# Fewer expert rows beside prompt half B's chains, more beside the blocks of the table

**Trace summary.** The page is one execution under the profiler, slowest core; times in us unless marked ns, Lnnn a source line. Parts: engine busy times, 40 slices in busy tenths (PEclk is TensorE's granted clock), DMA queues, the critical chain, the costliest instruction groups (busy, mean ns, idle before and its releaser), DMA issues.

```text
span 4662.5 us, 61529 instructions
## 1 busy us (share of the span) xinstructions
PE 4116.3 (88%) x23624; PEld 3587.9 (77%) x23624; DVE 3098.0 (66%) x4546; ACT 916.1 (20%) x1325; POOL 1309.7 (28%) x822
## 2 busy tenths in 40 slices
PE   7999999999899999999886788999999999577555
PEld 7999999999789887887775677887888888353222
DVE  7434344435557557887678786797788357688776
ACT  4334433324333321110000000000000004000100
POOL 0000000000000013444345233343345231467665
PEclk9999999999899999999998798999999999787777
DMA  5555678766356469999999799999899897999998
GB/s 215 197 205 190 220 282 294 274 242 206 124 206 234 164 265 410 414 393 404 423 388 404 314 405 408 393 423 414 354 414 423 357 364 277 412 406 399 422 421 356
DMA packets 303262, 1528.97 MB, mean 328 GB/s; under 512 B 36394, under 2 KB 108538, under 8 KB 134948
## 3 DMA queue, kind: packets, MB, share of 16 engines
q0 software_dynamic: 114288, 830.54, 43.3%
q1 hardware_dynamic: 188772, 695.78, 39.6%
HBM read 1450.06 MB, written 76.13 MB: 327 GB/s over the span
## 4 chain that ended last, share of the span: by engine, by line
PE 57%; DMA 22%; DVE 9%; issue 5%; DVEq 3%; POOL 3%; ACT 2%; ACTq 0%; SPq 0%; POOLq 0%
PE psum L579 27%; PE psum L3273 14%; DMA sb_ring<-in_peer_v,sb_idx_all 8%; PE psum L640 7%; DMA sb_raw<-in_wstream 4%; DMA sb_ring<-in_peer_u,sb_idx_all 3%; DMA sb_raw_u<-in_wstream 3%; POOL sb_ring L3086 2%; PE psum L3529 2%; DVE sb_ring L3107 1%; DVE sb_acc L3112 1%; PE psum L2325 1%; DVE sb_acc_b L3430 1%; PE psum L3511 1%; DVEq L2354 1%
## 5 line engine op out<-in xcount | busy, mean ns | idle before, releaser
L579 PE MATMUL psum<-sb_actr,sb_split 128*128 128x264 f32 x8112 | 1010.6, 286 | 36.5 <-DVE sb_split L563 20.4
L579 PEld LDWEIGHTS psum<-sb_actr,sb_split 128*128 128x128 f32 x8112 | 999.2, 190 | 42.4 <-issue 25.9
L563 DVE TENSOR_TENSOR sb_split<-sb_raw,sb_split 128x2048 fp32r<-128x2048 f32 x201 | 460.5, 2292 | 638.2 <-ACT sb_split L559 637.1
L2997 POOL DMA_INDIRECT sb_ring<-in_peer_u,sb_idx_all x256 | 413.2, 1614 | 1172.1 <-DVE sb_dots L3107 550.3
L3112 DVE SCALAR_TENSOR_TENSOR sb_acc<-sb_ring,sb_coef,sb_acc 128x2048 f32<-128x2048 f32 x256 | 601.7, 2350 | 130.7 <-DMA sb_ring<-in_peer_v,sb_idx_all 115.5
L3107 DVE CUSTOM_DVE_ANT_0 sb_ring<-sb_ring,sb_htok 128x2048 f32<-128x2048 f32 x264 | 594.8, 2290 | 128.7 <-DMA sb_ring<-in_peer_u,sb_idx_all 123.1
L2997 POOL DMA_INDIRECT sb_ring<-in_peer_v,sb_idx_all x256 | 433.3, 1693 | 667.8 <-DVE sb_acc L3112 575.3
L3529 PE MATMUL psum<-sb_ring,sb_diag 128*128 128x512 f32 x512 | 343.5, 833 | 244.4 <-DMA sb_ring<-in_peer_v,sb_idx_all 237.3
L3430 DVE SCALAR_TENSOR_TENSOR sb_acc_b<-sb_ring,sb_coef_b,sb_acc_b 128x2048 f32<-128x2048 f32 x192 | 451.3, 2351 | 133.2 <-DMA sb_ring<-in_peer_v,sb_idx_all 119.5
L3086 POOL DMA_INDIRECT sb_ring<-in_peer_v,sb_idx_all x256 | 431.3, 1685 | 270.7 <-DVE sb_acc_b L3430 130.3
L3529 PEld LDWEIGHTS psum<-sb_ring,sb_diag 128*128 128x128 f32 x512 | 132.3, 272 | 440.2 <-DMA sb_ring<-in_peer_v,sb_idx_all 270.6
(11 more groups left out here) (446 smaller groups left out, 4216.7 us busy)
## 6 DMA issues: line engine op xcount, KB each, us to landing
sb_raw<-in_wstream SPq DMA_DIRECT2D x398, 1024.0 KB, 7.8
sb_raw_u<-in_wstream SPq DMA_DIRECT2D x64, 1024.0 KB, 16.3
sb_states<-in_state SPq DMA_DIRECT2D x32, 512.0 KB, 3.9
sb_states_t<-in_stateT SPq DMA_DIRECT2D x32, 512.0 KB, 4.4
out_gla_s<-sb_states SPq DMA_DIRECT2D x32, 512.0 KB, 3.1
dram_z<-sb_zst SPq DMA_DIRECT2D x121, 132.0 KB
dram_z_b<-sb_zst SPq DMA_DIRECT2D x65, 128.0 KB
sb_vrow<-dram_v SPq DMA_DIRECT2D x8, 1024.0 KB, 5.4
```

The costliest lines, as they stand in the source:

```text
L563: nc.vector.tensor_tensor(split[:, slot, 1, :], raw[:, slot, :], split[:, slot, 0, :], ALU.subtract).then_inc(lo_ready, 1)
L579: last = nc.tensor.matmul(psum[:, bank, 0:ntok], w[a], acts(b, kt), start=(i == 0 and a == 0 and b == 0), stop=(i == len(kts) - 1 and a == 1))
L2997: nc.gpsimd.indirect_dma_start(ring[g % RING][:], None, ins[table], bass.IndirectOffsetOnAxis(ap=col, axis=0)) \
```

**Old kernel.**

| what | value |
|---|---|
| median of 3 runs | 4662.38 us |
| the profiled execution's own time, its span | 4664.21 us, 4662.5 us |
| TensorE busy, VectorE busy, ScalarE busy, GpSimd busy | 88%, 66%, 20%, 28% |
| mean granted TensorE clock | 0.936 of full speed |
| HBM read, written; mean rate over the span | 1450.06 MB, 76.13 MB; 327 GB/s |
| chain that ended last, by engine | PE 57%; DMA 22%; DVE 9%; issue 5%; DVEq 3%; POOL 3% |

**Reference program.**

```python
def block(args):
    hb, ib, gb = args                                  # 128 tokens, their 8 x 16 experts, their gates
    a = jnp.einsum('nhkd,nd->nhk', u_tab[ib], hb)
    coef = (gb * jax.nn.gelu(a.astype(jnp.float32), approximate=False)).astype(hb.dtype)
    return jnp.einsum('nhk,nhkd->nd', coef, v_tab[ib])
```

```python
s = jnp.einsum('bthd,bmhd->bhtm', q, mem_k) * (XA_DH ** -0.5); p = jax.nn.softmax(s, axis=-1)
mixed = jnp.einsum('gts,bnsgd->bntgd', w, vc) + b_s[:, :C].T[None, None, :, :, None]
merged = g[:, :, 0] * (branch_a @ w_br_gla) + g[:, :, 1] * (branch_b @ w_br_gmlp) + g[:, :, 2] * (branch_c @ w_br_xattn)
x = x + merged @ w_out;  x = x + peer_ffn(rmsnorm(x, norm_ffn_g[l]), *peer_w)
```

**Modification.** The calls of `beside` in B's attention go from seven rows to one, those of the spatial stage from eight to none, that between the sum of squares and the reciprocal of B's norm from six to one. The merge of branch A takes 3 or 2 rows in turn instead of 3 for its first 12 outputs, and the merge of branch C one for each output instead of 2 and 1 in turn. By the counts in the code 295 rows are gone when the table begins before the change and 262 after it, so that the table's blocks take 247 instead of 214.

```diff
--- before.py
+++ after.py
@@ -2183,9 +2183,7 @@
                 nc.vector.tensor_tensor(br2[:, 1, :, GP:WA], att_s[:], br2[:, 0, :, GP:WA], ALU.subtract).then_inc(br_lo, 1)
             for h in range(HEADS):
                 if h + 2 < HEADS:
-                    beside(2)
                     maxima(h + 2)
-                    beside(1)
                     divide(h + 2)
                 if g.samples:
                     dve.wait_ge(br_hi, h + 2)
@@ -2559,19 +2557,16 @@
             if k == 7:
                 gated_lo(dve, 2)
 
-        def dve_spatial(dve, g, beside):
+        def dve_spatial(dve, g):
             dve.wait_ge(vn_stored, 16)
             dve_spatial_masks(dve, g)
             dve.wait_ge(sp_loaded, 64)
             dve.wait_ge(guv_loaded, 64)
             for u in range(g.units):
                 norm_gv_first(dve, g, u)
-                beside(3)
                 norm_gv_second(dve, g, u)
                 if u > 0:
-                    beside(1)
                     gate_gv(dve, g, u - 1)
-            beside(1)
             gate_gv(dve, g, g.units - 1)
 
 
@@ -2848,7 +2843,7 @@
             dve.drain().then_inc(sums_ready, 1)
             dve.wait_ge(spread_ready, 5)
             nc.vector.tensor_scalar(ssum[:, 0:WB], psum[:, 4, 0:WB], 1.0 / D, EPS, ALU.mult, ALU.add).then_inc(root_in, 1)
-            beside(6)
+            beside(1)
             dve.wait_ge(root_out, ROOTS_X1[1] + 1)
             nc.vector.reciprocal(rstd[:, 0:WB], rstd[:, 0:WB])
             dve.drain()
@@ -3635,14 +3630,14 @@
                     next(rows, None)
 
             dve_project_b(dve, beside)
-            dve_merge_b(dve, N_BA, N_BC, beside, lambda k: 3 if k < GATES_B else 2)
+            dve_merge_b(dve, N_BA, N_BC, beside, lambda k: 3 if k < GATES_B and k % 2 == 0 else 2)
             dve_attention(dve, GB, beside)
-            dve_merge_b(dve, N_BC, N_BB, beside, lambda k: 2 - k % 2)
-            dve_spatial(dve, GB, beside)
+            dve_merge_b(dve, N_BC, N_BB, beside, lambda k: 1)
+            dve_spatial(dve, GB)
             dve_merge_b(dve, N_BB, N_OUT, beside, lambda k: 1)
             dve.drain().then_inc(merged_ready, 1)
             dve_out_b(dve, beside)
-            assert 270 < gone[0] < 300, gone
+            assert 250 < gone[0] < 300, gone
             dve_table(dve, beside, gone[0])
             assert 500 < gone[0] <= U_ROWS, gone
             dve_last(dve, beside)
```

**Predicted.** The prediction took VectorE's chains to bound the stages ahead of the table and DMA to bound the table: 67 us won less 28 us paid, about 39 us less, likeliest 4623 us, range 4588 to 4652 us.

**Effect.** The edit hardly moved the run time (-0.43%).

The changed kernel takes 4644.39 us (median of 12 runs, 4636.38 to 4651.19), the kernel before 4664.12 us (12 runs, 4650.35 to 4668.09). The ratio is 0.9957, its 95% interval 0.9947 to 0.9966: about 20 us faster, half of the 39 us forecast, and inside the range of 4588 to 4652 us.

A forecast was written before the change was run, and what follows sets the result against it.

The forecast's parts named there:

- 67 us won ahead of the table: Attention, spatial stage, norm, merge C and merge A: 33 rows taken out there save about 67 us.
- TensorE stands behind VectorE's chains ahead of the table: Attention and spatial stage: VectorE busy 33.78 of 41 and 33.76 of 38 us; TensorE waits 12.58 and 15.55 us for norms.
- spatial stage 20.7 us (17 forecast): Spatial stage: taking out 8 rows wins about 17 of their 19 us.
- norm 14.5 us (12): Norm: taking out 5 rows wins 12 us.
- merge A 8.9 us (7): Merge A: taking out six rows wins 7 us of 15, since TensorE is mostly busy there anyway.
- the attention gives back 11 us: Attention: 6 rows leave, taking 11 us of their 14 off the path.
- merge C gives back 20 us, 2.5 us for each of 8 rows: Merge C: full for DMA at 412 GB/s, a 1.05 MB row takes about 2.5 us, so eight rows save 20 us.
- the table costs 28 us: Table: 33 more rows make 394.6 MB, 933 us at 423 GB/s or 962 at 410; 946 taken, 28 us more.
- TensorE's 897 us of busy time for a floor that can't be lowered: Table: TensorE is busy for 897 us, so that stage can't be made shorter.
- has room: Table: VectorE can take the 33 added rows, being idle for 238 of 918 us.

The follow-up runs named there:

- merges alone: Changed kernel with 19 rows put back into the attention, the spatial stage and the norm, merges A and C still thinned: 4640.30 us, ratio 0.9945 to the kernel before.
- chains alone: Changed kernel with merges A and C put back (14 rows); attention, spatial stage and norm stay thinned: 4640.78 us, ratio 0.9951 to the kernel before.

**Why the prediction was right in direction and twice too large.**

The forecast was 39 us less: 67 us won ahead of the table, 28 us paid in it. Measured were 20 us less (ratio 0.9957, 0.9947 to 0.9966); in the profiled executions 61.2 us were won from merge A to the table, 39.5 us paid in the table and 1.8 us behind it.

**The main cause of the outcome.** Rows taken out of VectorE's chains shorten the waits of TensorE (spatial stage 45.0 to 24.3 us, norm 26.6 to 12.1 us). But each of the 529 calls must run somewhere, with its 1.05 MB, and the table had little room left for bytes. 92 of its 128 blocks now begin late for their weights, where 41 did; such a block takes 7.56 us or more, one whose weights are there 6.91 us, and the table takes 957.4 instead of 917.9 us. With the bytes of 33 rows in it left out, and all of VectorE's work kept, no block waited, the table took 885.1 us and the kernel 4569.33 us. So nearly two thirds of what was won ahead of the table (39.5 of 61.2 us) was paid back in transfers. Against the forecast the table cost 11.5 us more, the attention gave 9.7 us less and merge C 8.4 us less; the spatial stage, the norm and merge A gave 8 us more than forecast, and stages without a term in the sum 4 us.

**That TensorE stands behind VectorE's chains ahead of the table** was right, and the largest terms came out: spatial stage 20.7 us (17 forecast), norm 14.5 us (12), merge A 8.9 us (7). In merge A it was a single wait, that of TensorE for the last product that VectorE gates, 9.37 us before and 0.52 us after.

**That the attention gives back 11 us** was wrong: 1.3 us. The step counted the rows and not what comes with them. A 9.2 us search for the 16 best experts is tied to the row number, and with six rows fewer in merge A it moved between the attention's maxima and its divisions, where TensorE now waits 13.49 us instead of 4.16. With these searches two rows later the attention took 27.8 instead of 34.1 us; the time didn't fall but rose, by 7.6 us (ratio to the kernel before 0.9976, 0.9966 to 0.9987, against 0.9957), merges A and C taking 11.4 us more.

**That merge C gives back 20 us, 2.5 us for each of 8 rows,** was wrong for the change as it was made: 11.6 us. The step priced merge C by itself. With the two merges thinned and the rows of the attention, the spatial stage and the norm kept as before, merge C went from 89.7 to 70.0 us, 19.7 us less and just what was forecast. With those rows gone too, it took 78.1 us: VectorE stands there for 16.0 us waiting for gates to be loaded (7.8 us with the rows kept), and the stage's rate is 383 GB/s (402 with the rows kept, 410 before), so part of what its rows left free stays empty. Why VectorE waits longer for the gates with the thinned attention ahead stays open.

**That the table costs 28 us** was the largest miss: 39.5 us. The step divided the table's bytes by the rate of full stretches and took 946 us for the whole. The bytes were too few: 399.6 MB moved instead of 394.6, since a 1 MB reload of the accumulator fell into the table's time, and the remaining 4 MB are, as far as the counts show, gathers issued ahead of it that landed in it. That is 12 us at 423 GB/s. Also, total bytes over the best rate is only a lower bound: the 399.6 MB would give 945 us by it, and the table took 957.4. And the step took TensorE's 897 us of busy time for a floor that can't be lowered; with the bytes of 33 rows left out TensorE was busy for 884.5 of 885.1 us, so the table before already stood 33 us above its products, with 41 blocks late for their weights.

**What the prediction didn't ask is how the price of a row changes with their number.** With 14 rows moved (merges alone) the table took 2.8 us more, with 19 (chains alone) 19.4 us, with all 33 39.5 us. The merges alone took 4640.30 us (0.9945, 0.9924 to 0.9966, of the kernel before), the chains alone 4640.78 us (0.9951, 0.9932 to 0.9971), and both intervals overlap that of the whole change: each half brings all of the gain, and the second half nothing more. Counted from the start of merge A, single executions took 17.4 us less with the chains alone, 25.7 us less with the merges alone and 19.9 us less with both. The room can be estimated from the traces: a block of 6.91 us at 423 GB/s takes 2.92 MB; 1.05 MB are its weights and 0.07 MB its store, and what is left is 1.72 rows, 220 in 128 blocks. The kernel before had 214. That 14 or 19 more rows cost less than 2.5 us each although they pass this mark goes with VectorE's waits for ScalarE (104.8 us in all before), in which transfers fell to 297 and 332 GB/s; they are 65.1 us with the 14, 58.4 us with the 19 and 17.4 us with the 33. This is a reading of the traces and not shown by a run: in the kernel before, two exponentials made earlier halved these waits, to 53.7 us, and the kernel became 20.5 us slower (ratio 1.0050, 1.0037 to 1.0063); VectorE then stood for 68.2 us at the table's end, and 55 blocks waited for weights instead of 41. How the even spread and the number of rows share in the table's time stays open.

**The weights have no right of way.** Their median time from issue to landing in the table went from 16.3 to 23.0 us in the changed kernel, that of the gathers from `peer_v` from 17.1 to 19.1 us. The Trainium skill, page "DMA: Bandwidth & Descriptors", section "Queues, rings and completion order", says that each DMA engine goes round the queues it has work for and drains a packet from one before it turns to the next. The trace agrees as far as it goes: both kinds of transfer slow down, 16.3 to 23.0 us and 17.1 to 19.1 us, and neither is spared. The order of the packets isn't seen in it. With the bytes of 33 rows left out the weights landed in 11.3 us.

**What to carry to other kernels.**

Before moving work into a stage that "has room", work out the room of each resource for one period of that stage: here VectorE was idle for 238 us of the table, but by the estimate above the transfers had room for six more rows. Work that is tied to a counter moves when the counter does: list what else hangs on it, and where each piece lands. When a change has two halves that feed the same sink, time each alone; here each gave all of the gain. A stage priced by itself can give less when the stage ahead of it changes too: merge C gave back 19.7 us alone and 11.6 us with the rest.

**What the runs showed of the hardware.**

The transfers of this core reach 423 to 424 GB/s in the fullest windows of 100 us of the table, before and after the change, and none of these windows shows more; slices of 2 us scatter about it, up to 456 GB/s in merge C. The Trainium skill gives in "DMA: Bandwidth & Descriptors", section "Specifications", a fabric ceiling of 435 GB/s; the measured 423 to 424 GB/s of the windows lie 3% below it, the kernel running on one core.

A mean of 413 GB/s over 885 us went by without a single wait of TensorE for its weights (33 gathers cut to 64 bytes a partition), where 392 GB/s over 918 us in the kernel before came with 41 waits. The mean rate of this stage doesn't tell whether it is held up; the count of waits does: the tables of all kernels profiled here lie near 885 us plus 0.8 us for each block that waited (41: 917.9; 48: 920.7; 55: 933.6; 64: 937.3; 92 and 94: 957.4; none is off by more than 5 us).
